# Filling TensorE's waits with products of constants in an eight-core encoder trunk

### Which function is being tuned?

```
mod = silu(c) @ ada_w[l] + ada_b[l]                  # 6 parts of 1024: shift, scale, gate, twice
h = norm(x, g0) * (1 + sc_m) + sh_m
out = rwkv7(h) if l == 0 else attention(h)           # time mixing, both directions; or grouped-query attention
x = x + g_m * norm(out, g1)
h = norm(x, g2) * (1 + sc_f) + sh_f
f = (silu(conv3(h @ w_up_u)) * (h @ w_up_g)) @ w_down
x = x + g_f * norm(f, g3)
```

### What does the change do?

A helper `idle_products(count, b)` multiplies `ones` by `ones` `count` times into the first 128 columns of bank b. Nothing reads the result, and no semaphore is raised. TensorE executes it after the last columns of the first modulation (24), after the rates of pair 0 (38), ahead of the two turns of the first norm (16 and 20), ahead of the two turns of the second (12 and 18), and ahead of the own turn of the third norm and behind it (34 and 14): eight calls, 176 products. One wait is added, on `gated`, ahead of the third call; no other engine's order changes.

```diff
+            def idle_products(count, b):
+
+                for _ in range(count):
+                    mm(ps[:, b, 0:P], ones, ones, start=True, stop=True, skip_group_check=True)
...
             first_columns(BATCH - 1)
+            idle_products(24, 7)
...
             lora_rates(0, (7, 1))
+            idle_products(38, 5)
...
-            for I in range(2):
-                turn(I)
+            pe.wait_ge(gated, KT)
+            idle_products(16, 6)
+            turn(0)
+            idle_products(20, 5)
+            turn(1)
...
-            for I in range(2, 4):
-                turn(I)
+            idle_products(12, 1)
+            turn(2)
+            idle_products(18, 5)
+            turn(3)
...
             gate_rows(3, 6)
+            idle_products(34, 3)
             turn_own(1, 0)
+            idle_products(14, 3)
```

### What did one profiled run look like?

How to read it: one execution, slowest core, us unless ns; L and a number is a source line. 1 busy time by engine, 2 the same in 40 slices (tenths; PEclk the granted TensorE clock), 3 DMA queues, 4 the chain that set the end, 5 groups by cost and what they waited for, 6 DMA issues and landing times.

```text
span 935.6 us, 22384 instructions; the slowest of 8 cores (917.3 to 935.6 us)
## 1 busy us (share of the span) xinstructions
PE 780.5 (83%) x9670; PEld 605.8 (65%) x9670; DVE 539.6 (58%) x1013; ACT 447.0 (48%) x815; POOL 130.5 (14%) x182
## 2 busy tenths in 40 slices
PE   3799975778899888988895999999996768488886
PEld 1499964456576665766574999999884636344443
DVE  0387846534354544644335877776445655589985
ACT  1455442333354434542335555555436644676764
POOL 0000014331423324231000000000002332000000
PEclk9889997898897989999798899999997989799998
DMA  8996431643535335353132466655660434478881
GB/s 263 332 326 210 137 135 59 199 141 112 195 99 200 119 131 173 122 186 137 51 142 64 152 183 184 182 180 180 205 201 23 136 135 136 133 257 281 292 280 70
DMA packets 37826, 157.72 MB, mean 169 GB/s; under 512 B 4448, under 2 KB 6304, under 8 KB 31200
## 3 DMA queue, kind: packets, MB, share of 16 engines
q1 hardware_dynamic: 37728, 156.29, 51.2%
HBM read 155.85 MB, written 0.26 MB: 167 GB/s over the span
## 4 chain that ended last, share of the span: by engine, by line
PE 39%; DVE 11%; ACT 5%; issue 2%; POOLq 0%; POOL 0%; ACTq 0%; DVEq 0%
PE ps L1080 6%; DVE split_w L1665 5%; PE ps L1180 5%; PE ps L1118 5%; PE ps L1119 5%; PE ps L1120 5%; PE ps L938 2%; PE ps L1247 2%; ACT split_w L1265 1%; PE ps L588 1%; PE ps L925 1%; PE ps L884 1%; ACT squares L1499 1%; DVE up_rows L2182 1%; PE ps L1211 1%
## 5 line engine op out<-in xcount | busy, mean ns | idle before, releaser
L1665 DVE TENSOR_TENSOR split_w<-raw_w,split_w 128x1024 fp32r<-128x1024 f32 x174 | 212.9, 1235 | 64.3 <-ACT split_w L1265 63.0
L1265 ACT ACTIVATE split_w<-raw_w 128x1024 fp32r<-128x1024 f32 x184 | 192.9, 1054 | 77.2 <-PE ps L1080 30.8
L1118 PE MATMUL ps<-h_hi,split_w 128*128 128x256 f32 x352 | 100.0, 284 | 0.0
L1119 PE MATMUL ps<-h_lo,split_w 128*128 128x256 f32 x352 | 99.6, 283 | 0.0
L1120 PE MATMUL ps<-h_hi,split_w 128*128 128x256 f32 x352 | 99.6, 283 | 0.0
L1247 PE MATMUL ps<-split_w,ho_hi 128*66 128x512 f32 x176 | 58.0, 412 | 12.8 <-DVE split_w L1665 9.3
L1118 PEld LDWEIGHTS ps<-h_hi,split_w 128*128 128x128 f32 x352 | 67.7, 192 | 0.4 <-DVE h_lo L2028 0.4
L1119 PEld LDWEIGHTS ps<-h_lo,split_w 128*128 128x128 f32 x352 | 67.6, 192 | 0.0
L1120 PEld LDWEIGHTS ps<-h_hi,split_w 128*128 128x128 f32 x352 | 67.6, 192 | 0.0
L639 PE MATMUL ps<-x_split,split_w 128*128 128x256 f32 x192 | 56.3, 293 | 7.0 <-DVE x_split L1705 7.0
L1277 ACT ACTIVATE unit_row<-ps 128x256 f32<-128x256 f32 x48 | 18.2, 380 | 87.8 <-PE ps L588 79.0
(11 more groups left out here) (308 smaller groups left out, 1612.7 us busy)
## 6 DMA issues: line engine op xcount, KB each, us to landing
raw_w<-in_up SPq DMA_DIRECT2D x88, 512.0 KB, 4.6
late_unit<-in_ada_w SPq DMA_DIRECT2D x40, 1024.0 KB, 5.8
raw_w<-in_down SPq DMA_DIRECT2D x44, 512.0 KB, 4.7
raw_w<-in_proj_w SPq DMA_DIRECT2D x24, 512.0 KB, 10.6
first_unit<-in_ada_w SPq DMA_DIRECT2D x8, 1024.0 KB, 19.6
raw_w<-in_rw_o SPq DMA_DIRECT2D x8, 512.0 KB, 3.9
raw_w<-in_at_q SPq DMA_DIRECT2D x8, 512.0 KB, 3.5
raw_w<-in_at_o SPq DMA_DIRECT2D x8, 512.0 KB, 4.8
```

Of the source, the lines that this page charges most:

```text
L1118: mm(bank(up_bank(t, x)), wh[:, o:o + P], h_hi[:, k], start=(k == 0), stop=False)
L1119: mm(bank(up_bank(t, x)), wh[:, o:o + P], h_lo[:, k], start=False, stop=False)
L1265: A(split_w[:, piece_part[n], 0], raw_w[:, n % NRAW], ACT.Copy).then_inc(w_hi, 1)
L1665: V.tensor_tensor(split_w[:, piece_part[n], 1], raw_w[:, n % NRAW], split_w[:, piece_part[n], 0].bitcast(F32), ALU.subtract).then_inc(w_lo ...
```

### How fast was the old version?

| | us |
|---|---|
| median of 3 runs | 936.5 (933.39 to 938.08) |
| the profiled execution | 937.51 |
| its span, core 0, the slowest | 935.6 |
| spans of the 8 cores | 917.3 to 935.6 |
| mean granted clock of the 8 cores | 0.916 to 0.937 |

### What was predicted before the run?

TensorE or VectorE bounds by stage, with cold-clock products after TensorE's waits on the path; 2.3 + 1.7 + 0.85 + 1.2 + 2.05 = 8.1 us takes the profiled 937.5 to 929.4, the median to 928.4; range 924 to 934.5.

### Faster or slower?

New time over old: 0.9957, so close to no change.

Over 20 runs the changed kernel's median is 930.8 us, that of the kernel before beside it 933.7; the ratio is 0.9957 (0.9941 to 0.9973), 4.0 us less where 8.1 were summed. (The medians are over all runs and lie 3.0 us apart; the ratio compares only runs in which both dies ran undisturbed, and some of either kernel's did not.) Two more series beside the experiments gave 0.9932 (0.9906 to 0.9958) and 0.9953 (0.9933 to 0.9973). The profiled execution took 926.09 us, its slowest core 924.3. This pair of profiles is therefore a kind draw, and shows where time went better than how much.

The account below looks back on a forecast made before the run.

Parts of the forecast that it names:

- Price of a product: Each added 128-column float32 product costs 0.22 us at full clock, 0.45 at half; 0.22 taken, 39 us in all.
- If a call's last product ends after the chain's result is there: A sign of being wrong: an added call outlasts the wait on VectorE and ScalarE that it should fill.
- Projections: First projections: 26 cold products run warm, winning 2.3 us on core 0, bounds 0 and 2.5.
- Case 3: VectorE takes the gain of the projections and of the last stage, leaving 4.3 us, 932.2 us; chance 0.10.
- Grams: Grams ahead of VectorE's second masking: 16 records at 0.21 us become 0.11, winning 1.7 us, bounds 1 and 2.9.
- First norm: Second turn of the first norm: 1.97 us cold becomes 1.1 warm, winning 0.85 us, bounds 0.8 and 1.7.
- Second: Second norm: turn and selection win 2.4 us on TensorE, 1.2 passes the second key piece's split; bounds 0.8, 2.4.
- Third norm: Own turn wins 0.5 us, first 8 up products 1.55; 2.05 together, bounds 0.5 and 3.
- Case 2: The norms' transposing turns let the clock fall, so the gain is 5.1 us, 931.4 us; chance 0.17.
- The stages behind are TensorE's, so it passes through.: Behind the first projections: their 2.3 us gain carries through the later stages.
- These costs are 0 while the wait covers them: At all eight calls: added products cost nothing inside their wait; without cover each costs 0.22 us.
- Case 5: The slowest core hides the gain; a bad draw of 4 us in the scan leaves 932 to 936; chance 0.10.

Follow-up runs that it names:

- e5_shift: The kernel before, with none of the change, plus 62 float32 products of 8 columns ahead of the projections; ratio to before 1.032.
- e9_wide: The changed kernel with its first two calls as 12 products of 256 columns, and 19 of 256 plus 1 of 128; ratio to before 0.9921.

### Why was the prediction right or wrong?

- *Price of a product,* 0.22 us: 0.228 with the tail. On core 0 each call fits its wait, with 0.37 to 1.62 us left. On cores 4 and 7 the call of 38 didn't. The clock had fallen ahead of it, at 133.3 us on core 4, among the products of the rates, which stand between waits of 2.65 and 0.91 us; it came back within the call. The call took 10.3 us, and the grams began 0.6 and 0.7 us after VectorE's last result, where the other cores need 0.05. "If a call's last product ends after the chain's result is there" was one of my signs of being wrong, and it came on two cores of eight. I had priced every product warm, "as each call follows products at 1.00". Core 4, windows and rows:

```profile
133.40:136.80 3.40, 2.49 (x7) 1.51 (x5) 1.40 (x5) 1.31 (x3) 1.30 (x2) 0.50 0.82 318
136.80:140.20 3.40, 3.40 (x18) 3.40 (x17) 3.27 (x7) 2.90 (x5) 1.67 (x2) 0.51 0.39 116
140.20:147.00 6.80, 6.80 (x63) 6.80 (x62) 5.80 (x17) 1.14 (x3) 5.22 (x6) 1.00 0.01 4
...
136.80 10.26 PE L617 MATMUL ps<-ct 128*128 128x128 f32 x76
145.88 0.42 DVE L1825 TENSOR_TENSOR arn<-r_all,s_inc 64x256 f32<-64x256 f32 x1
146.89 3.74 PE L746 MATMUL ps<-arn,kbn 128*128 128x128 f32 x32
```

- *Projections,* 2.3: 2.4 on core 0, for which it was summed (83.8 to 81.4 us), and 1.5 in the mean of the cores. The mean lacks what cores 5 and 7 lost to the cold first piece (it took 4.4 us there and 3.0 on the others), and cores 1 to 3 had less cold time before, so less to win. Case 3 is not what happened, though VectorE does set the pace of the first pieces: its loops, with the operation more that I had named and not priced, are 3.00 us apart where TensorE's warm pieces take 2.83, 0.4 us in all. Core 0 after:

```profile
44.36 0.42 DVE L1719 TENSOR_TENSOR x_split<-x_mix,x_split 128x256 fp32r<-128x256 f32 x1
...
47.36 0.42 DVE L1719 TENSOR_TENSOR x_split<-x_mix,x_split 128x256 fp32r<-128x256 f32 x1
...
50.36 0.42 DVE L1719 TENSOR_TENSOR x_split<-x_mix,x_split 128x256 fp32r<-128x256 f32 x1
```

- *Grams,* 1.7: 1.5 by the stage, 1.7 by the first interval. *First norm,* 0.85: 0.9. *Second,* 1.2: 0.9. The gates named there (second group of records, low parts behind the turn, the split of the second key piece) fit these sizes; none was tested by itself.
- *Third norm,* 0.5 + 1.55: 0.4 + 2.5. The upper bound was the right one: the cold stretch behind the stall at 826 is gone, as the window of 820 to 838 shows; it is gone on all eight cores.
- *Case 2,* turns that let the clock fall: no. The windows over the two norms hold eight transposes at a time, 1.3 or 0.8 us of idleness and the calls, all at 1.00. The rule of the Trainium skill that I weighed (TensorE: Matmul & The Clock Gate, Part 4, PE-mode transpose) says that the full clock doesn't engage for transposes; in this trace it stays at 1.00 over turns of 1.09 us between float32 products. What a longer run of transposes alone would do, no run here shows.
- *"The stages behind are TensorE's, so it passes through."* This is the step that failed. The second interval of the scan took 3.4 us, about all that had been won ahead of it, and 8.1 − 3.4 = 4.7, which stands against 4.6 and 5.0 us measured in mean span and 4.0 in the ratio. That it fits so well is in part chance: from the first late unit on, the scan was 1.3, 2.0, 2.2 and 4.0 us longer than before in the four profiles with these calls at shift 248. I had asked who waits for the added products and what memory they touch, and not what 248 more instructions do to the stream. "These costs are 0 while the wait covers them" is true of time alone.
- *Case 5,* a gain hidden by the draw of the slowest core, may give the series their spread (0.9932 to 0.9957 for one kernel), not the missing half. The end 8 us sooner, looked for in one execution, wasn't the test: that execution was 11.4 us sooner, and the median of the runs 3.0.
- *The numbers.* The median of 930.8 lies within 924 to 934.5. The room in that range was made for cases 2, 3 and 5, and none of them is what took the other half of the gain; that the number fell inside is luck as far as the mechanism goes. The chance of 0.72 was for a gain of over 4.7 us. The measured 4.0 belongs to the 0.22 for "same".

### What carries over to other kernels?

Filling a wait with products of a constant keeps the clock at 1.00, at the price in time that the nearest row shows, if the clock is up when they begin and the wait covers them with little idle time to spare; with 1.9 us left it fell here on two cores. Measure the wait on every core, as it differed by 1.2 us between them. But in an unrolled kernel each added instruction moves all later edges of the instruction blocks; in this kernel's scan, which is dense in small instructions and has bulk loads beside it, that was worth more than the change (12 us of 930 between equal fillings). Look for idle time that "issue" ends, compare stages that the change didn't touch, and fill with few wide products, so that the count can be chosen.

### What did the runs show of the hardware?

Products of 8 columns are not cheap, and didn't keep the clock here. Core 5 of e5_shift, the added line, and windows within it:

```profile
33.88 22.25 PE L625 MATMUL ps<-ct 128*128 128x8 f32 x124
...
36.00:38.00 2.00, 2.00 (x20) 2.00 (x20) 1.13 (x2) 0.00 (x0) 0.00 (x0) 1.00 1.03 353
38.00:40.00 2.00, 2.00 (x15) 2.00 (x14) 1.97 (x5) 0.00 (x0) 0.00 (x0) 0.67 0.98 356
44.00:46.00 2.00, 2.00 (x11) 2.00 (x11) 0.00 (x0) 0.00 (x0) 0.00 (x0) 0.50 0.00 0
```

TensorE has a record in flight all the time, and the granted clock goes from 1.00 to 0.50; a product of 8 columns took 0.20 us at 1.00 (20 records in 2 us) and 0.36 at 0.50, one of 128 columns 0.23. The products of 256 columns in e9_wide took 5.47 us for 12, 0.46 each, at 1.00.
